# Hybrid decoder trunk on eight cores: the transposed copies of two projection outputs are sent through DRAM

## The chip, the cores and the metric

The kernel runs on the eight cores of one Trainium2 chip. Each core takes one of the eight batch rows (2048 positions of 1024 channels) through the whole two-layer trunk and exchanges nothing with the others. The metric is the device time of the slowest core, in microseconds. The engines are called as the profile calls them: PE (TensorE matmul), PEld (its weight loads), DVE (VectorE), ACT (ScalarE), POOL (GpSimd) and SP (SyncE, which here only issues transfers). A name with a q (SPq, ACTq) is that engine's instruction queue, where it issues DMAs and waits.

## What is computed

Cut to what matters here (the full reference runs the same layer twice and ends in one more RMSNorm):

```python
h = rms_norm(x, norm1)
z = h @ w_in                       # u_a 512 | v_b 2*512 | u_c 512 | gates 3*1024 channels
y_a = s5_mixer(u_a, ...)  @ ssm_w_proj    # 32 groups of 16 channels, 64 complex states each
y_b = conv_module(v_b, ...)               # GLU, causal depthwise convolution of 31 taps, LayerNorm, SiLU
y_c = pool_mixer(u_c, ...)                # means over 2, 4, 8, 16 positions, per 128 channels
merged = gates[0] * y_a + gates[1] * y_b + gates[2] * y_c
x = x + merged @ w_out
h = rms_norm(x, norm2)
x = x + (silu(h @ w_gate) * (h @ w_up)) @ w_down
```

## The kernel before

Activations lie with channels on the 128 partitions and positions along the free dimension, in four blocks `b` of 512 positions (two halves of 256). A matrix product of the input projection is a chain of eight 128x128 by 128x512 matmuls into one PSUM bank (`proj`, the matmul itself is line L922 in `chain`).

The three mixers want another layout. The state-space mixer reads `UD`, in which a partition is a position within a group of eight times a channel within a group of 16, and the pooling and convolution mixers read `UC` and `HC`, with 32 channels of each block on 32 partitions. So the output of the input projection is written by ACT (u and p, lines L1301 and L1319) or DVE (c, L1452) from PSUM to a staging tile `STG[k]` (128 partitions, 4 tiles m of 512 positions, bf16, 512 KB) and from there carried by DMA into rows: `u_rows` (L702 on SP, L1310 on ACT) into `UD`, `uc_rows` (L715) into `UC`, `hc` (L732) into `HC`. Every piece moved is 256 positions of bf16, 512 bytes. A u block takes 16 DMAs of 32 KB. In layer 0 SP issues all 16; in layer 1 SP and ACT issue eight each, ACT's standing in its own instruction stream between the PSUM evictions. A pool block takes 8 DMAs of 64 KB, all from SP, each to the partitions of one group.

The order of all work is one list written by `course()`; every engine goes through it in order and takes its own part. What touches the change, in each layer:

- u blocks 0 to 3 (in layer 0 between the setup of the state-space matrices on DVE; in layer 1 beside the second layer's first norm, whose last block, and the spill of that block of the residual to DRAM on SP, stand between u blocks 0 and 1);
- p blocks 0 and 1, c blocks 0 to 3, p blocks 2 and 3. Beside them runs the state-space mixer: `st1` (PE, L1008, reads all of `UD`, so it waits for every u block to be landed), then per part `scan` steps on DVE (L1449, L1673) with tables `TAB` that SP brings in (`tab_in`, L743 and L753);
- in layer 0 SP also writes the inner matrix of the mixer to DRAM in 32 small DMAs (`k_out`, L782) between `uc_rows` of p block 1 and the first `hc`;
- convolution blocks 0 and 1 (PE, L1081, weights in slots that POOL loads, L865), evicted by ACT to `CV` (L1364). `CV[1]` lies over `STG[2]` and `STG[3]`, so its first eviction waits until `hc` of c block 2 and `uc_rows` of p block 3 have left these tiles;
- `st2` of the four parts (PE, L1028 and L1032), which needs the banks of convolution block 1, `edge` (PE, L1050, which waits for all of `UC`), `pool` (PE, L1061) and the LayerNorm sums (`ln_stat`, L1096); then the rest of the layer, nearly all matmuls of L922.

Staging tiles are used again: c blocks 0 and 1 take over the tiles of u blocks 2 and 3, c blocks 2 and 3 those of c blocks 0 and 1, p block 3 that of c block 3, and the state tile `HPREV` lies over those of u blocks 0 and 1 and p blocks 0 and 1. Each reuse waits for the transfer out of the tile.

Weights come in 512 KB slots (`SLOT`, six of them, fp32 in DRAM and bf16 on chip), each loaded by POOL when the matmuls on the slot's previous content are done.

Of the kernel before, what the change touches and what calls it, by code (L numbers as in the profile page):

```python
# [12 lines left out]
NL = 2  # L13
# [446 lines left out]
def build_once(table):  # L460
# [16 lines left out]
    s_g = nc.dram_tensor("g_mid", [4, 8, 16, 8, 256], BF16, kind="Internal").ap()  # L477
    s_tab = nc.dram_tensor("tab_mid", [NL, 4, 128, 2, 4, 256], F32, kind="Internal").ap()
# [99 lines left out]
    def ds(name):  # L578

        if name not in DS:  # L580
            DS[name] = Tally(nc, "d_" + name, 16, table)
        return DS[name]
# [62 lines left out]

    def u_landed(e, l, b):

        for name in "uv"[:1 + l]:
            e.wait_ge(ds("%s%d_%d" % (name, l, b)).sem, ds("%s%d_%d" % (name, l, b)).at())

    def u_row(b, gg, h):

        f = 4 * h + b
        to = UD[16 * f:16 * f + 16].rearrange("p (m g) c -> p m g c", g=8)[:, :, gg]
        return to, STG[b][16 * gg:16 * gg + 16, :, 256 * h:256 * h + 256]
# [22 lines left out]
    def sync(e):  # L678
# [17 lines left out]
        def u_rows(l, b):  # L696
            t = ds("u%d_%d" % (l, b))
            e.wait_ge(A.sem, A.at("u", l, b, 3))
            for gg in range(8):
                for h in range(l, 2):  # L700
                    to, of = u_row(b, gg, h)
                    e.dma_start(out=to, in_=of).then_inc(t.sem, t.tick())  # L702

        def uc_rows(l, b):
            k = stage("p", b)[0]
            t = ds("stg%d" % k)
            if l == 0:
                for i in range(2):
                    e.wait_ge(ds("tab%d" % i).sem, ds("tab%d" % i).at(l, i))
            e.wait_ge(A.sem, A.at("p", l, b, 3))  # L710
            for gg in range(4):
                for a in range(2):
                    to = UC[32 * b:32 * b + 32, :, a, 2:258].rearrange("p (m g) c -> p m g c", g=4)[:, :, gg]
                    of = STG[k][32 * gg:32 * gg + 32][:, :, 256 * a:256 * a + 256]
                    e.dma_start(out=to, in_=of).then_inc(t.sem, t.tick("p", l, b))  # L715
# [183 lines left out]
    def tensor(e):  # L899
# [136 lines left out]
        def edge(l):  # L1036
# [4 lines left out]
            for b in range(NB):  # L1041
                t = ds("stg%d" % stage("p", b)[0])
                e.wait_ge(t.sem, t.at("p", l, b))
# [166 lines left out]
    def scalar(e):  # L1210
# [92 lines left out]
        def u_rows(l, b):  # L1303
            if l == 0:
                return
            t = ds("v%d_%d" % (l, b))
            e.wait_ge(A.sem, A.at("u", l, b, 3))
            for gg in range(8):
                to, of = u_row(b, gg, 0)
                e.dma_start(out=to, in_=of).then_inc(t.sem, t.tick())  # L1310

# [115 lines left out]
        def up(l, ci, fi, b):  # L1427
            if len(sg) > 1:
# [7 lines left out]
                     inside=inside, square=square, stat=stat, u=u, u_rows=u_rows, p=p, c=c, st2=st2,  # L1436
# [8 lines left out]
    def vector(e):  # L1445
# [160 lines left out]
        def c(l, b, m):  # L1606
            k, had = stage("c", b)
            if m == 0:
                if had[0] == "u":
                    u_landed(e, l, had[1])  # L1610
                else:
                    e.wait_ge(ds("stg%d" % k).sem, ds("stg%d" % k).at("c", l, had[1]))
            e.wait_ge(A.sem, A.at("cb", l, b, m))
            stt(STG[k][:, m], TG[(4 * b + m) % 3][:, :], 1.0, ps[:, bank("ca", l, b, m)], ALU.add,
                ALU.mult).then_inc(V.sem, V.tick("ca", l, b, m))

        def scan(l, pt, k):
# [35 lines left out]
            elif k == 8:  # L1653
                if pt > 1:
                    e.wait_ge(ds("stg%d" % (pt + 2)).sem, ds("stg%d" % (pt + 2)).at("p", l, pt - 2))
                else:
                    u_landed(e, l, pt)
# [243 lines left out]
```

## Time and profile before

| | us |
|---|---|
| median of two runs | 2047.7 (2047.35 to 2048.06) |
| profiled execution | 2046.5 |
| its span on the slowest core (7) | 2044.6 |
| spans of the eight cores | 2035.6 to 2044.6 |
| PE busy | 1947.6 (95%) |
| DVE, ACT, POOL busy | 997.6, 630.0, 156.1 |
| mean granted TensorE clock of core 7 | 0.988 of full |

The page is of core 7. All times in rows are microseconds from the start of its span. The span and the profiled execution's own time differ by 1.9 us, which lie around the instructions. A row of a timeline gives the start, the time taken, the engine and line, the operation, and in brackets how long the engine had been idle before and what released it.

### The profile page before, as it was taken

What the parts mean: (1) busy time and instruction counts of PE and PEld (TensorE: products, weight loads), DVE (VectorE), ACT (ScalarE), POOL (GpSimd) and SP (SyncE); (2) the same over time, 40 slices, a digit from 0 to 9 for tenths busy, and PEclk for the clock granted to TensorE, in tenths of its full rate; (3) what the DMA queues carried; (4) which work ended last, traced back from release to release, by engine and by line L of the source; (5) the groups of instructions that cost most, each with busy time, mean ns of one, the idle gap of its engine ahead of it and who ended that gap; (6) DMA issues with size and microseconds to landing.
All of it is one profiled execution on the core that took longest, in us unless ns stands there. A gap on an engine that the chain in (4) does not pass through costs nothing.

```text
span 2044.6 us, 29196 instructions; the slowest of 8 cores (2035.6 to 2044.6 us)
## 1 busy us (share of the span) xinstructions
PE 1947.6 (95%) x10484; PEld 884.6 (43%) x10484; DVE 997.6 (49%) x1437; ACT 630.0 (31%) x1040; POOL 156.1 (8%) x226
## 2 busy tenths in 40 slices
PE   4798999999999999999989999999999999999996
PEld 1344444444444444444434444444444444444442
DVE  6789564444554444422453886444446223133236
ACT  6423772222333103221332258222224110101123
POOL 1001000000220000000220000000012000000011
PEclk9999999999999999999999999999999999999998
DMA  8658641212432123232376784212252220312103
GB/s 227 143 94 145 126 99 31 41 27 37 144 63 41 32 43 73 62 74 41 95 192 119 145 161 86 60 21 42 42 145 42 42 42 6 68 32 52 32 10 165
DMA packets 80107, 160.52 MB, mean 79 GB/s; under 512 B 17632, under 2 KB 50784, under 8 KB 77152
## 3 DMA queue, kind: packets, MB, share of 16 engines
q0 software_dynamic: 22352, 80.19, 23.6%
q1 hardware_dynamic: 55056, 77.41, 12.8%
q8 instruction: 88, 1.44, 0.3%
q10 hardware_dynamic: 2560, 1.05, 0.3%
q14 instruction: 51, 0.42, 0.1%
HBM read 195.68 MB, written 27.39 MB: 109 GB/s over the span
## 4 chain that ended last, share of the span: by engine, by line
PE 82%; DVE 7%; ACT 3%; issue 3%; SPq 2%; ACTq 1%; POOL 1%; DMA 1%; DVEq 0%; POOLq 0%
PE ps L922 78%; DVE h L1452 2%; DVE tmp L1449 2%; PE ps L1081 2%; ACTq L1310 1%; SPq L782 1%; POOL sq L859 1%; PE ps L1061 1%; DVE tmp L1673 1%; ACT sq L1281 1%; SPq L715 1%; DVE x L1452 1%; SPq L702 1%; DVE hprev L1449 0%; PE ps L1096 0%
## 5 line engine op out<-in xcount | busy, mean ns | idle before, releaser
L922 PE MATMUL ps<-h,slot 128*128 128x512 bf16 x5376 | 1204.3, 381 | 13.7 <-DVE h L1452 6.6
L922 PEld LDWEIGHTS ps<-h,slot 128*128 128x128 bf16 x5376 | 526.2, 98 | 652.9 <-issue 28.8
L1449 DVE TENSOR_TENSOR actb<-ps,sgf 128x512 bf16<-128x512 f32 x176 | 121.5, 691 | 416.1 <-PE ps L922 395.9
L922 PE MATMUL ps<-actb,slot 128*128 128x512 bf16 x1408 | 305.9, 379 | 0.0
L1431 ACT ACTIVATE sgf<-ps 128x512 f32<-128x512 f32 x176 | 105.0, 597 | 628.0 <-PE ps L922 621.5
L1452 DVE SCALAR_TENSOR_TENSOR acc<-gt,ps 128x512 f32<-128x512 f32 x180 | 123.4, 687 | 238.2 <-PE ps L922 235.1
L1424 ACT ACTIVATE gt<-ps,hb 128x512 f32<-128x512 f32 x192 | 131.1, 687 | 332.9 <-PE ps L922 332.8
L922 PEld LDWEIGHTS ps<-actb,slot 128*128 128x128 bf16 x1408 | 137.8, 98 | 166.1
L865 POOL DMA_DIRECT2D slot<-wts x144 | 76.4, 533 | 1556.9 <-PE ps L922 1389.9
L1449 DVE TENSOR_TENSOR x<-ps,x 128x512 f32<-128x512 f32 x192 | 129.8, 688 | 130.4 <-PE ps L922 130.4
L1281 ACT ACTIVATE sq<-x 128x512 bf16<-128x512 f32 x160 | 94.1, 624 | 124.4 <-DVE x L1452 65.6
L1452 DVE SCALAR_TENSOR_TENSOR h<-x,cols_s,rs 128x512 bf16<-128x512 f32 x128 | 94.3, 807 | 64.3 <-ACT rs L1293 64.3
L922 PE MATMUL ps<-mg,slot 128*128 128x512 bf16 x512 | 114.9, 386 | 5.1 <-DVE mg L1452 5.1
L922 PE MATMUL ps<-g,slot 128*128 128x512 bf16 x384 | 94.0, 379 | 0.0
L859 POOL TENSOR_TENSOR sq<-sq 128x512 bf16<-128x512 bf16 x60 | 71.4, 1190 | 191.7 <-ACT sq L1281 191.0
L922 PEld LDWEIGHTS ps<-mg,slot 128*128 128x128 bf16 x512 | 50.7, 99 | 68.3 <-issue 10.1
L922 PE MATMUL ps<-yb,slot 128*128 128x512 bf16 x256 | 65.7, 379 | 1.0 <-DVE acce L1452 1.0
L922 PE MATMUL ps<-po,wpr 128*128 128x512 bf16 x256 | 65.7, 379 | 0.0
L922 PE MATMUL ps<-sq,onesb 128*128 128x512 bf16 x100 | 28.2, 418 | 38.3 <-ACT sq L1281 31.7
L1081 PE MATMUL ps<-hc,slot 128*32 128x512 bf16 x1152 | 63.7, 379 | 0.0
L922 PEld LDWEIGHTS ps<-g,slot 128*128 128x128 bf16 x384 | 37.3, 98 | 46.0 <-issue 1.7
L1452 DVE SCALAR_TENSOR_TENSOR x<-ps,x 128x512 f32<-128x512 f32 x64 | 41.2, 681 | 30.4 <-PE ps L922 30.4
(138 smaller groups left out, 1032.4 us busy)
## 6 DMA issues: line engine op xcount, KB each, us to landing
slot<-wts POOLq DMA_DIRECT2D x150, 512.0 KB, 7.1
x<-xT SPq DMA_DIRECT2D x16, 512.0 KB, 17.7
x<-xT SPq DMA_DIRECT2D x4, 2048.0 KB, 18.9
x_mid<-x SPq DMA_DIRECT2D x4, 2048.0 KB, 8.3
x<-x_mid SPq DMA_DIRECT2D x4, 2048.0 KB, 17.8
outT<-x SPq DMA_DIRECT2D x4, 2048.0 KB, 6.4
uc<-stg SPq DMA_DIRECT2D x64, 64.0 KB, 6.7
hc<-stg SPq DMA_DIRECT2D x32, 128.0 KB, 2.9
```

The source lines that it names most:

```text
L702: e.dma_start(out=to, in_=of).then_inc(t.sem, t.tick())
L715: e.dma_start(out=to, in_=of).then_inc(t.sem, t.tick("p", l, b))
L782: e.dma_start(out=s_k[16 * s:16 * s + 16, :, j, 16 * s:128], in_=KS[32 * j:32 * j + 16, :, 0:128 - 16 * s]).then_inc(t.sem, t.tick(l))
L859: e.tensor_tensor(out=SQ[:, kt - 1], in0=SQ[:, kt - 1], in1=SQ[:, kt], op=ALU.add).then_inc(G.sem, G.tick("pair", n, b))
L865: e.dma_start(out=slot(n)[:, :], in_=d_w[LOADS[n][0], LOADS[n][1]]).then_inc(t.sem, t.tick(n))
L922: ins = e.matmul(out, lhsT=a, rhs=b, start=k == 0, stop=k == len(pairs) - 1)
L1081: t = e.matmul(halves(ps[32 * gg:32 * gg + 32, i]), lhsT=w[:, (n % 64) * 32:(n % 64) * 32 + 32], rhs=taps(HC, 4, 4 * gg + m, a), start=a = ...
L1281: e.activation(out=SQ[:, kt], in_=X[:, b, kt], func=AF.Square).then_inc(A.sem, A.tick("square", n, b, kt))
L1424: e.activation(out=GT[i % 8][:, :], in_=ps[:, bank("gate", l, j, b, k)], func=AF.Tanh, bias=HB[:, l, k * 8 + j:k * 8 + j + 1], scale=0.5). ...
L1431: e.activation(out=SGF[len(sg) % 2][:, :], in_=ps[:, bank("upg", l, ci, fi, b)], func=AF.Silu).then_inc(A.sem, A.tick("upg", l, ci, fi, b))
L1449: return e.tensor_tensor(out=out, in0=a, in1=b, op=op)
L1452: return e.scalar_tensor_tensor(out=out, in0=a, scalar=s, in1=b, op0=op0, op1=op1)
```

## The change

`u_rows` and `uc_rows` now write the staging tile to a DRAM tensor in two DMAs of 256 KB each (one per half of the 512 positions), wait until both have landed, and read the rows back in two more DMAs of 256 KB into `UD` or `UC`. All of them are issued by SP, in both layers; ACT's `u_rows` is taken out. In layer 0 the wait of `uc_rows` for the two tables that lay over `UC` now stands between the writing and the reading DMAs. Waits that only need the staging tile to be free (`u_left`, and the semaphore `stg%d` of the p blocks) now go by the writing DMAs; `st1` (`u_landed`) and `edge` (`uc_in%d`) go by the reading ones.

```diff
+    s_u = nc.dram_tensor("u_mid", [NL, 8, 512, 256], BF16, kind="Internal").ap()
+    s_p = nc.dram_tensor("p_mid", [NL, NB, 2, 512, 256], BF16, kind="Internal").ap()
...
+    def u_left(e, l, b):
+
+        e.wait_ge(ds("u_out%d_%d" % (l, b)).sem, ds("u_out%d_%d" % (l, b)).at())
+
     def u_landed(e, l, b):
 
-        for name in "uv"[:1 + l]:
-            e.wait_ge(ds("%s%d_%d" % (name, l, b)).sem, ds("%s%d_%d" % (name, l, b)).at())
+        e.wait_ge(ds("u_in%d_%d" % (l, b)).sem, ds("u_in%d_%d" % (l, b)).at())
...
         def u_rows(l, b):
-            t = ds("u%d_%d" % (l, b))
+            t, r = ds("u_out%d_%d" % (l, b)), ds("u_in%d_%d" % (l, b))
             e.wait_ge(A.sem, A.at("u", l, b, 3))
-            for gg in range(8):
-                for h in range(l, 2):
-                    to, of = u_row(b, gg, h)
-                    e.dma_start(out=to, in_=of).then_inc(t.sem, t.tick())
+            for h in range(2):
+                e.dma_start(out=s_u[l, 4 * h + b].rearrange("(m p) c -> p m c", p=128),
+                            in_=STG[b][:, :, 256 * h:256 * h + 256]).then_inc(t.sem, t.tick())
+            e.wait_ge(t.sem, t.at())
+            for h in range(2):
+                f = 4 * h + b
+                e.dma_start(out=UD[16 * f:16 * f + 16], in_=s_u[l, f].rearrange("(q p) c -> p q c", p=16)
+                            ).then_inc(r.sem, r.tick())
 
         def uc_rows(l, b):
             k = stage("p", b)[0]
-            t = ds("stg%d" % k)
+            t, r = ds("stg%d" % k), ds("uc_in%d" % b)
+            e.wait_ge(A.sem, A.at("p", l, b, 3))
+            for a in range(2):
+                e.dma_start(out=s_p[l, b, a].rearrange("(m p) c -> p m c", p=128),
+                            in_=STG[k][:, :, 256 * a:256 * a + 256]).then_inc(t.sem, t.tick("p", l, b))
             if l == 0:
                 for i in range(2):
                     e.wait_ge(ds("tab%d" % i).sem, ds("tab%d" % i).at(l, i))
-            e.wait_ge(A.sem, A.at("p", l, b, 3))
-            for gg in range(4):
-                for a in range(2):
-                    to = UC[32 * b:32 * b + 32, :, a, 2:258].rearrange("p (m g) c -> p m g c", g=4)[:, :, gg]
-                    of = STG[k][32 * gg:32 * gg + 32][:, :, 256 * a:256 * a + 256]
-                    e.dma_start(out=to, in_=of).then_inc(t.sem, t.tick("p", l, b))
+            e.wait_ge(t.sem, t.at("p", l, b))
+            for a in range(2):
+                e.dma_start(out=UC[32 * b:32 * b + 32, :, a, 2:258], in_=s_p[l, b, a].rearrange("(q p) c -> p q c", p=32)
+                            ).then_inc(r.sem, r.tick(l))
...
-        def u_rows(l, b):
-            if l == 0:
-                return
-            t = ds("v%d_%d" % (l, b))
-            e.wait_ge(A.sem, A.at("u", l, b, 3))
-            for gg in range(8):
-                to, of = u_row(b, gg, 0)
-                e.dma_start(out=to, in_=of).then_inc(t.sem, t.tick())
```

In `edge` the wait is on `uc_in%d`; in DVE's `c` and `scan` the wait is `u_left` in place of `u_landed`.

## Rows read from the trace of the kernel before

**Rows 1.** The page: the chain that ended last, by engine.

```profile
PE 82%; DVE 7%; ACT 3%; issue 3%; SPq 2%; ACTq 1%; POOL 1%; DMA 1%; DVEq 0%; POOLq 0%
```

**Rows 2.** Timeline of PE, layer 1: u stage, first st1, first LayerNorm sum.

```profile
1060.71 8.79 PE L922 MATMUL ps<-h,slot 128*128 128x512 bf16 x40 [1.84 <-ACT rs L1290]
1073.38 15.66 PE L922 MATMUL ps<-h,slot 128*128 128x512 bf16 x64 [3.87 <-ACT stg L1301]
...
1099.86 1.06 PE L1008 MATMUL ps<-ud,w 128*64 128x256 bf16 x16
...
1202.29 1.88 PE L1096 MATMUL ps<-lt,onesf 128*128 128x512 f32 x2
```

**Rows 3.** Timeline of ACT, layer 1: its own row DMAs of one u block.

```profile
1063.37 8.94 ACTq L1310 DMA_DIRECT2D ud<-stg  x8
```

**Rows 4.** Timeline of PE, layer 0: first st1, inner matrix, second st2, first LayerNorm sum.

```profile
95.33 1.06 PE L1008 MATMUL ps<-ud,w 128*64 128x256 bf16 x16 [2.63 <-DMA ud<-stg]
...
103.59 1.07 PE L989 MATMUL ps<-wc,fbt 64*32 64x128 bf16 x64 [3.64 <-DVE wc L1449]
...
205.55 1.01 PE L1028 MATMUL ps<-ud,km 128*128 128x256 bf16 x4 [7.50 <-DVE lt L1449]
...
218.22 1.10 PE L1096 MATMUL ps<-lt,onesf 128*128 128x512 f32 x2 [0.33 <-ACT edge L1348]
```

**Rows 5.** Timeline of ACT: evictions of convolution block 1, layers 0 and 1.

```profile
202.35 2.42 ACT L1364 ACTIVATE cv<-ps,cols_s 128x512 f32<-128x512 f32 x4 [13.47 <-DMA uc<-stg]
1184.17 2.42 ACT L1364 ACTIVATE cv<-ps,cols_s 128x512 f32<-128x512 f32 x4 [5.50 <-DMA uc<-stg]
```

**Rows 6.** Stretches: us, busy of PE, PEld, DVE, ACT, POOL, granted clock, DMA share, GB/s.

```profile
1052.00:1067.00 15.00, 13.16 (x62) 5.84 (x61) 5.39 (x8) 3.92 (x7) 0.00 (x0) 1.00 1.07 203
1080.00:1100.00 20.00, 19.63 (x94) 8.68 (x93) 0.00 (x0) 6.63 (x12) 1.58 (x3) 1.00 1.00 189
179.50:201.50 22.00, 18.55 (x316) 8.90 (x313) 21.20 (x23) 3.35 (x5) 2.64 (x5) 0.97 1.05 193
1163.00:1190.00 27.00, 27.00 (x380) 13.18 (x377) 26.20 (x31) 9.52 (x16) 3.17 (x6) 1.00 1.05 195
204.00:210.00 6.00, 4.45 (x27) 2.15 (x28) 5.34 (x6) 4.28 (x8) 0.00 (x0) 0.50 0.12 20
```

**Rows 7.** DMA queues from 177 to 203 us: packets, MB, share of 16 engines.

```profile
q0 software_dynamic: 864, 3.15, 69.8%
q1 hardware_dynamic: 2304, 1.05, 17.9%
```

**Rows 8.** The same from 1194.5 to 1199 us, where SP writes g_mid to DRAM.

```profile
q1 hardware_dynamic: 1379, 0.63, 79.6%
```

**Rows 9.** The tile gr, 1195 to 1199 us: eight DMAs of 64 KB to DRAM.

```profile
DMA to landing us min/median/max: 2.0/2.1/2.2
```

**Rows 10.** Timeline of ACT, layer 0: the last eviction of the last u block.

```profile
81.50 0.60 ACT L1301 ACTIVATE stg<-ps 128x512 bf16<-128x512 f32 x1 [1.13 <-PE ps L922]
```

**Rows 11.** Timeline of DVE, layer 0: first scan step, first product of c block 2.

```profile
98.59 2.35 DVE L1449 TENSOR_TENSOR tmp<-tab,ps 128x1024 f32<-128x1024 f32 x2 [0.27 <-DMA tab<-ph]
140.99 0.69 DVE L1452 SCALAR_TENSOR_TENSOR stg<-tg,ps 128x512 bf16<-128x512 f32 x1 [2.05 <-DMA hc<-stg]
```

**Rows 12.** Timeline of SP, layer 0: rows of p blocks 0 and 1, then k_out.

```profile
101.53 13.23 SPq L715 DMA_DIRECT2D uc<-stg  x16
114.97 20.67 SPq L782 DMA_DIRECT2D k_mid<-ks  x32
```

**Rows 13.** The tile ud, 1082 to 1090 us: last u block of layer 1.

```profile
L1310 ACTq DMA_DIRECT2D ud<-stg x8: 595/628/953, 1082.9 to 1087.9; - x8
DMA to landing us min/median/max: 4.8/5.6/6.1
```

**Rows 14.** DMA issues of the page: all row DMAs of the c blocks.

```profile
hc<-stg SPq DMA_DIRECT2D x32, 128.0 KB, 2.9
```

**Rows 15.** The tile hc, 155.7 to 156.3 us: last two DMAs of c block 2.

```profile
DMA to landing us min/median/max: 8.1/11.4/14.7
```

More of the change, by code:

```diff
@@ L644, in stage @@
         return 2 + b % 2, ("u", 2 + b) if b < 2 else ("c", b - 2)
+    def u_left(e, l, b):
+        e.wait_ge(ds("u_out%d_%d" % (l, b)).sem, ds("u_out%d_%d" % (l, b)).at())
     def u_landed(e, l, b):
-        for name in "uv"[:1 + l]:
-            e.wait_ge(ds("%s%d_%d" % (name, l, b)).sem, ds("%s%d_%d" % (name, l, b)).at())
[L651 to L655, printed above, removed]
+        e.wait_ge(ds("u_in%d_%d" % (l, b)).sem, ds("u_in%d_%d" % (l, b)).at())
     def wrap_out(l, hq):
@@ L1041, in edge @@
             for b in range(NB):
-                t = ds("stg%d" % stage("p", b)[0])
-                e.wait_ge(t.sem, t.at("p", l, b))
+                e.wait_ge(ds("uc_in%d" % b).sem, ds("uc_in%d" % b).at(l))
             e.wait_ge(G.sem, G.at("uc_pad", l))
@@ L1435, in scalar @@
         parts = dict(z_dt=z_dt, z_mag=z_mag, turn_a=turn_a, turn_s=turn_s, z_sin=z_sin, z_cos=z_cos, z_fbt=z_fbt, in_mats=in_mats,
-                     inside=inside, square=square, stat=stat, u=u, u_rows=u_rows, p=p, c=c, st2=st2,
+                     inside=inside, square=square, stat=stat, u=u, p=p, c=c, st2=st2,
                      edge=edge, pool=pool, conv=conv, ln_sum=ln_sum, ln_stat=ln_stat, ln_rs=ln_rs, ln_apply=ln_apply,
@@ L1609, in c @@
                 if had[0] == "u":
-                    u_landed(e, l, had[1])
+                    u_left(e, l, had[1])
                 else:
@@ L1656, in scan @@
                 else:
-                    u_landed(e, l, pt)
+                    u_left(e, l, pt)
                 e.wait_ge(V.sem, V.at("scan", l, pt, 7))
```

## The prediction

> **What bounds the kernel now.** I read the page first: PE makes 82% of the chain that ended last [rows 1], and it is busy for 95% of the span. So time can be won or lost only where PE stands still, and the change can reach only the two stretches in which the rows are made, about 35 to 220 us and 1045 to 1205 us. There I went through the timeline of PE and looked at what ended each stop, then followed the late ones back through ACT, DVE and SP.
>
> In layer 1 PE loses 1.84 and 3.87 us in the u stage [rows 2], because ACT, which must free the banks, is issuing its half of the row DMAs (8.94 us for one block [rows 3]). PE also runs slowly after the long one: 64 matmuls take 15.66 us there, against 8.79 for 40, which would be 14.1 for 64 [rows 2]. Without these, `st1` would be reached at 1099.86 - 1.84 - 3.87 - 1.6 = 1092.6.
>
> In layer 0 the first `st1` waits 2.63 us for rows, but the inner matrix right behind it waits for DVE until 103.59 anyway [rows 4]. The costly stop comes late: ACT holds the evictions of convolution block 1 for 13.47 us until the rows of p block 3 have left their staging tile, at 202.35 [rows 5], the second `st2` starts at 205.55 [rows 4], and PE then runs at 0.50 of its clock up to 210 [rows 6]. The same wait is 5.50 us in layer 1, ended at 1184.17 [rows 5], and there it costs PE nothing.
>
> The view that decides is the stretches with the DMA share. In three of the four places where the change adds transfers the DMA engines have no room left: shares of 1.07, 1.00, 1.05 and 1.05 at 1052-1067, 1080-1100 (both the layer-1 u stage), 179.5-201.5 and 1163-1190 [rows 6]. What fills them is weights: 864 packets at 69.8% of 16 engines over 26 us [rows 7] is 0.698 x 16 x 26 / 864 = 336 ns a packet; 3.15 MB are six slots, so 144 packets or 3.0 us of all 16 engines a slot.
>
> **The price of a block.** On chip a piece costs 0.179 x 16 x 26 / 2304 = 32 ns; the 2304 packets are 2048 pieces and 16 more for each of 16 DMAs [rows 7]. Written to DRAM it costs 0.796 x 16 x 4.5 / 1379 = 42 ns [rows 8]. A u block has 1280 packets now, 2.6 us of all engines; a p block 1152, 2.3 us. After the change the writing takes 1056 packets x 42 / 16 = 2.8 us. Reading 512-byte pieces back from DRAM is in no row. I bound it by 32 ns, the on-chip piece, and by 84, twice the write, and take 42, the only row of such pieces with one end in DRAM: 2.8 us (2.1 to 5.5). A block goes from about 2.5 to 5.6 us: **+3 us of all DMA engines a block** (+2.3 to +6). Each direction also has a floor from issue to landing, 2.0 us for free engines [rows 9], and the two now stand one behind the other.
>
> **Issues.** SP's own time hardly changes: 16 or 8 issues at some 0.6 us become four, but SP now stands at the wait between. Behind that wait are queued, in layer 0, the tables, the rows of the p blocks, `k_out` and the first `hc`; in layer 1 the spill of the last residual block (POOL's next weights stand behind that), the next u block, `km_in` and the p rows.
>
> **Layer 0, first half: +2 us (-2.3 to +6).** The last u block is evicted at 82.1 [rows 10]. Two issues (1.2), the floor and 2.8 of transfer, twice, land its rows at 82.1 + 2 x 6.0 = 94.1; a slot of weights in the way adds up to 3.0. The old ones landed at 95.33 [rows 4]. PE's next stop, on DVE, covers the difference, and DVE wants what `st1` makes at 98.59 [rows 11]. The tables are then queued behind the last u block's reads, and the p rows behind the tables: out of p block 0, its reads, out of p block 1. The last waits for two slots of weights on the way, so I put its second issue of reads at 117 where the old rows ended at 114.8 [rows 12]. `k_out` starts 2 us later, `hc` with it, and DVE's wait at 140.99 (2.05 us, on just that [rows 11]) grows by 2; DVE has no idle time behind it to give them back. If SP is early instead, that wait and the 0.27 us before the first scan step go [rows 11]: -2.3.
>
> **Layer 0, end: +2.5 us (-7.5 to +8).** The engines were full until 201.5 [rows 6]. Two p blocks add 6 us of work, and the last turn from writing to reading happens after the weights are through and so costs one bare floor, 2: the last reads land at 209.5. The last writes, on which `CV[1]` waits, land 2.8 + 2.0 earlier, at 204.7, against 202.35. Everything from there to the first LayerNorm sum (15.9 us, 202.35 to 218.22 [rows 4, 5]) moves with it; `edge` comes 10 us after the eviction and finds its rows landed. The lower end is that the writes slip past the weights and PE's stop of 7.50 [rows 4] goes; the upper end is a read at 84 ns and a slot of weights more in the way.
>
> **Layer 1, u stage: +9 us (-8 to +24).** The stops of ACT go. But the last rows landed at about 1087.9 + 4.8 = 1092.7 [rows 13], with the engines full. Four blocks add 12 us of work; some 3 us fit in the gap between the two full stretches of rows 6; the last block's two turns find no weights to hide behind and cost 2 x 2.0 and an issue, 5 in all. 1092.7 + 12 - 3 + 5 = 1107, so PE, ready at 1092.6, stands for 14 us and starts `st1` 7 us later than at 1099.86. After so long a stop it restarts at 0.50 of the clock, as at 204-210 [rows 6]; I take 2 us. The lower end is that PE never waits, the upper end reads at 84 ns.
>
> What speaks for it is how rows fare beside a stream of weights. One row DMA of 128 KB lands in 2.9 us in the median [rows 14], but the last two of c block 2 took 8.1 and 14.7 [rows 15], beside the weights of the convolution. The two are 32 pieces on each engine, and (14.7 - 2.9) / 32 = 0.37 us a piece, just one packet of weights (336 ns) and one piece (32 ns). So rows get one piece through for each packet of weights, and the writes of a u block, 64 pieces on each engine, are done only after the 9 packets of every slot that is queued. The Trainium skill (DMA: Bandwidth & Descriptors, Queues, rings and completion order) says that an engine turns between its queues by whole packets, typically 9 to 17 descriptors, which would give the rows a larger share: 64 pieces in four to seven turns. By that rule the u stage would end some 5 us sooner and the sum below be 2062. The 0.37 us a piece of rows 15 speak against so large a share for rows.
>
> **Layer 1, end: +6 us (0 to +10).** Full from 1163 to 1190 [rows 6]; 6 us of work and one floor more put the last reads at 1198 and the last writes at 1193.2, against 1184.17 [rows 5]. This 9 us is partly free, as PE had other waits there (DVE's last scan). With layer 0's 15.9 us from eviction to LayerNorm sum the sum would start at 1193.2 + 15.9 = 1209, against 1202.29 [rows 2]: 6.8; I take 6. After it both layers are matmuls back to back, which hide nothing.
>
> **Sum.** 2 + 2.5 + 9 + 6 = +19.5 on 2046.5, the profiled execution, is 2066.0. The median of the runs is 1.2 above that execution: **2067 us, 1.0% slower.**
>
> **Rivals.** *The coalesced transfers win* (chance 0.22). If rows pass the weights freely, as the DMAs of rows 9 do at 2.1 us each, a block takes some 10 us out and back, next to PE's 7 us a block, SP is never late, and all stops go: 1.84 + 3.87 + 1.6 = 7.3 us in layer 1 [rows 2], 7.5 at the end of layer 0 and 2.3 in its first half. 2047.7 - 17.1 = **2031**. The full DMA shares of rows 6 speak against it; the 13.47 us of rows 5 are there to be won. The Trainium skill would have this one (the same page, Rules for kernel authors: coalesce small transfers, as under 64 KB one pays mostly overhead). The trace bears it out for SP's issues and not for its landings.
>
> *Reading 512-byte pieces costs twice the writing* (0.15). The reads of a block take 5.5 us in place of 2.8. Then the u stage of layer 1 loses 11 more, each end 2.7 more, and the first half of layer 0, where two u and p blocks and the tables stand in a row, 5 more: +21.4, **2089**. No row shows such a read. It decides as soon as a read takes longer than the write it follows.
>
> *Gains and losses cancel* (0.13): the u stage of layer 1 lands at 1099, as before, and the ends lose what ACT's stops gave: 2044 to 2054, **2049**.
>
> That the change does not do what it says can be left out: the diff has every DMA in it.
>
> **How the numbers follow.** The forecast has 0.50, and 2055 to 2080 as its own range. For 8 in 10 I go down to 2033, half of the first rival, and up to 2093, past the middle of the second. A measurement of this kernel can tell about 2% from no change, 2006.7 to 2088.7. Faster than that: 0.01, as even the first rival is at 0.8%. Slower: half of the second rival and the forecast's tail, 0.11. Within: 0.88.
>
> **What would show it.** In the changed profile: `ACTq` gone from the u stage of layer 1 and PE's stops on ACT with it; in their place one stop before the first `st1` of layer 1, ended by the reads into `ud`, of 10 to 20 us (none if the first rival holds, over 25 with the second). The eviction of convolution block 1 should be released by the writes to `p_mid` after 202.35 in layer 0, and some 9 us later than 1184.17 in layer 1, counted from `st1`. The DMA share should be full for longer in all four stretches, and the landing of the reads, in the issues view, tells 42 from 84 ns. I am wrong if rows and weights don't compete as rows 15 say, or if the reads have a price that no row shows.

## The result, and the profile after

The changed kernel takes 2093.8 us in the median, against 2048.7 for the kernel before on the same chip: a ratio of 1.0227, with a 95% interval from 1.0208 to 1.0247. **It is 2.3% slower**; 2067 was predicted, with a range up to 2093. The profiled execution took 2094.1 us; its slowest core is again core 7, with a span of 2092.1, 47.5 more than before. Line numbers below are those of the kernel that a row belongs to; they shift by a few. Rows of a run are of its slowest core, where nothing else is said. In some executions the cores of one die run at a lower clock and take longer; all ratios compare the others alone, and a time given in us for a later run is its ratio times 2048.7.

The page of the changed kernel, the chain that ended last by engine:

```profile
PE 81%; DMA 6%; DVE 5%; ACT 3%; issue 2%; SPq 2%; POOL 1%; DVEq 0%; ACTq 0%; POOLq 0%
```

Its DMA issues, those of the u and p blocks (KB each, median us from issue to landing):

```profile
u_mid<-stg SPq DMA_DIRECT2D x16, 256.0 KB, 10.2
ud<-u_mid SPq DMA_DIRECT2D x16, 256.0 KB, 6.4
p_mid<-stg SPq DMA_DIRECT2D x16, 256.0 KB, 9.2
uc<-p_mid SPq DMA_DIRECT2D x16, 256.0 KB, 4.5
```

DMA has 6% of the chain, against 1% [rows 1]. By these medians the writes take longer than the reads, where the prediction took the two as equal; what stands beside them has a part in that, as shown below. Timeline of PE in the changed kernel, layer 0 and then layer 1:

```profile
100.46 1.92 PE L1013 MATMUL ps<-ud,w 128*64 128x256 bf16 x16 [7.46 <-DMA ud<-u_mid]
...
188.37 15.78 PE L1085 MATMUL ps<-hc,slot 128*32 128x512 bf16 x288
221.14 1.01 PE L1033 MATMUL ps<-ud,km 128*128 128x256 bf16 x4 [14.82 <-ACT cv L1359]
...
233.21 1.10 PE L1100 MATMUL ps<-lt,onesf 128*128 128x512 f32 x2 [0.33 <-ACT edge L1343]
...
1068.96 38.15 PE L927 MATMUL ps<-h,slot 128*128 128x512 bf16 x176
1136.06 1.92 PE L1013 MATMUL ps<-ud,w 128*64 128x256 bf16 x16 [28.95 <-DMA ud<-u_mid]
...
1249.63 1.10 PE L1100 MATMUL ps<-lt,onesf 128*128 128x512 f32 x2 [0.33 <-ACT edge L1343]
```

The stops that ACT made in layer 1 [rows 2] are gone: 176 matmuls run without one. Behind them PE now stands for 28.95 us. In layer 0 the first `st1` comes 5.1 us later than in [rows 4], the convolution 8.3 later (180.09 before), and the second `st2` has stood 14.82 us, not 7.50. ACT says why, with the same rows as [rows 5]:

```profile
217.95 2.42 ACT L1359 ACTIVATE cv<-ps,cols_s 128x512 f32<-128x512 f32 x4 [20.80 <-DMA p_mid<-stg]
...
1233.96 2.42 ACT L1359 ACTIVATE cv<-ps,cols_s 128x512 f32<-128x512 f32 x4 [17.54 <-DMA p_mid<-stg]
```

It waits for the **writes** of p block 3 to DRAM, which is all that frees the staging tile. The u stage of layer 1 is read on SP's timeline:

```profile
1069.04 1.37 SPq L699 DMA_DIRECT2D u_mid<-stg  x2
1083.59 0.85 SPq L704 DMA_DIRECT2D ud<-u_mid  x2
1084.53 0.43 SPq L824 DMA_DIRECT2D x_mid<-x  x1
1085.06 1.61 SPq L699 DMA_DIRECT2D u_mid<-stg  x2
1097.04 0.85 SPq L704 DMA_DIRECT2D ud<-u_mid  x2
1097.98 4.51 SPq L699 DMA_DIRECT2D u_mid<-stg  x2
1121.21 0.85 SPq L704 DMA_DIRECT2D ud<-u_mid  x2
1122.15 0.98 SPq L699 DMA_DIRECT2D u_mid<-stg  x2
1128.93 0.85 SPq L704 DMA_DIRECT2D ud<-u_mid  x2
```

From one block's writes to the next block's are 16.0, 12.9 and 24.2 us; PE makes a block in some 7. So the rows fall behind from the first block on. Only block 3's writes had neither weights nor the spill beside them: block 0's went out 2.4 us behind four weight loads (POOL, 1064.50), block 1's right behind the spill of the residual (`x_mid`), block 2's beside four more loads. Stretches of the changed kernel, with columns as in [rows 6]: the first trip to DRAM, the writes of block 2, those of block 3, its reads.

```profile
1064.00:1079.00 15.00, 15.00 (x71) 6.86 (x70) 5.39 (x8) 6.09 (x10) 2.66 (x5) 1.00 0.78 116
...
1098.00:1121.00 23.00, 9.11 (x43) 3.92 (x40) 0.00 (x0) 4.27 (x6) 1.32 (x3) 0.81 0.82 147
1121.00:1129.00 8.00, 0.00 (x0) 0.00 (x0) 0.69 (x1) 0.00 (x0) 0.00 (x0) 0.50 0.89 131
1129.00:1137.00 8.00, 0.94 (x10) 0.96 (x12) 0.00 (x0) 0.00 (x0) 0.00 (x0) 0.50 0.98 182
```

In the first two of them the DMA share is lower than before (0.78 and 0.82 against 1.07 and 1.00), though twice as much is to be moved; from 1064 to 1136 as a whole it is 0.84. The clock stands at 0.50, its lower level, while PE waits; the first `st1` takes 1.92 us at it, against 1.06.

How weights come to stand beside block 2 shows on POOL, which waits for the spill that SP issues behind block 0's reads. First the kernel before, then the changed one, where the spill's end comes 6.5 us later, counted from ACT's first u eviction (1047.74 before, 1063.18 here):

```profile
1074.32 0.53 POOL L872 DMA_DIRECT2D pt<-ptaps  x1 [23.10 <-DMA x_mid<-x]
```

```profile
1096.23 0.53 POOL L877 DMA_DIRECT2D pt<-ptaps  x1 [29.57 <-DMA x_mid<-x]
...
1097.21 1.05 POOL L870 DMA_DIRECT2D slot<-wts  x2
1100.75 0.53 POOL L870 DMA_DIRECT2D slot<-wts  x1 [2.48 <-PE ps L927]
1104.20 0.53 POOL L870 DMA_DIRECT2D slot<-wts  x1 [2.93 <-PE ps L927]
```

Four loads are released from 1097.21 on, beside the reads of block 1 (issued at 1097.04) and the writes of block 2 (1097.98). The two reads land after 10.5 and 22.1 us, the two writes after 18.5 and 22.7; all four together, then block 3's writes, issued when these loads were through, and its reads:

```profile
DMA to landing us min/median/max: 10.5/20.3/22.7
...
DMA to landing us min/median/max: 4.4/6.1/6.2
...
DMA to landing us min/median/max: 4.5/5.5/6.5
```

(The second line holds block 2's reads too, 4.4 and 6.1; block 3's writes took 6.1 and 6.2.) So reads beside the loads were slow as well, which the medians of the page hide. Cores differ by up to 18 us in span here, by 9 before, so I read four stages on the timelines of all eight cores, in one execution of each kernel. Where the interval of a run reaches into that of the changed kernel (hold_two, half_write, one_kb, kout_first), the readings below go by these stages and not by the ratio. Medians in us: the start of the first convolution in layer 0 (A); from there to the first LayerNorm sum (B); in layer 1 from ACT's first u eviction to the first `st1` (C), and from that `st1` to the first LayerNorm sum (D).

| kernel | A | B | C | D | ratio to before, 95% interval |
|---|---|---|---|---|---|
| before | 179.4 | 37.7 | 51.0 | 102.4 | 1 |
| changed | 186.6 | 44.1 | 68.3 | 112.6 | 1.0227 (1.0208 to 1.0247) |
| u_only | 182.4 | 39.1 | 68.8 | 104.7 | 1.0120 (1.0104 to 1.0136) |
| p_only | 184.6 | 43.7 | 51.2 | 110.7 | 1.0107 (1.0089 to 1.0125) |
| writes_ahead | 186.8 | 45.7 | 58.0 | 112.2 | 1.0180 (1.0160 to 1.0200) |
| weights_late | 186.4 | 45.6 | 56.2 | 114.8 | 1.0163 (1.0142 to 1.0185) |
| hold_two | 186.0 | 43.6 | 60.8 | 110.7 | 1.0184 (1.0151 to 1.0216) |
| half_write | 187.7 | 44.9 | 64.0 | 111.8 | 1.0207 (1.0177 to 1.0237) |
| one_kb | 185.7 | 43.0 | 67.9 | 109.3 | 1.0177 (1.0146 to 1.0208) |
| no_wait | 178.8 | 43.1 | 57.7 | 109.6 | 1.0122 (1.0102 to 1.0143) |
| kout_first | 183.0 | 44.2 | 67.4 | 111.6 | 1.0202 (1.0187 to 1.0217) |
| writes_first | 186.4 | 39.7 | 69.9 | 106.3 | 1.0150 (1.0128 to 1.0172) |
| repaired | 184.2 | 40.2 | 46.2 | 110.0 | 1.0063 (1.0045 to 1.0081) |
| repaired_one_kb | 182.0 | 36.2 | 45.5 | 108.3 | 1.0024 (1.0012 to 1.0036) |
| pool_rows | 178.7 | 35.7 | 43.9 | 102.4 | **0.9966** (0.9953 to 0.9978) |
| pool_swap | 184.8 | 30.6 | 43.9 | 106.2 | 0.9982 (0.9971 to 0.9992) |

The four losses of the changed kernel are 7.2, 6.4, 17.3 and 10.2 by these medians: 41 of the 45 us.

### The profile page after: what moved, and what is told of

Read it like the earlier page. It is cut to its first block, busy times and chain, and to the rows that moved or that the text cites. A ratio compares the mean times of both kernels' runs of the same rounds, so it can differ in the third digit from the quotient of the medians.

```text
span 2092.1 us, 29072 instructions; the slowest of 8 cores (2074.3 to 2092.1 us)
## 1 busy us (share of the span) xinstructions
PE 1948.3 (93%) x10484; PEld 885.0 (42%) x10484; DVE 997.5 (48%) x1437; ACT 630.5 (30%) x1040; POOL 156.1 (7%) x226
## 3 DMA queue, kind: packets, MB, share of 16 engines
q1 hardware_dynamic: 71952, 86.84, 15.2%
## 4 chain that ended last, share of the span: by engine, by line
PE 81%; DMA 6%; DVE 5%; ACT 3%; issue 2%; SPq 2%; POOL 1%; DVEq 0%; ACTq 0%; POOLq 0%
PE ps L927 77%; DMA u_mid<-stg 3%; DMA p_mid<-stg 2%; DVE h L1447 2%; PE ps L1085 2%; DVE tmp L1444 1%; SPq L787 1%; PE ps L1065 1%; POOL sq L864 1%; ACT sq L1285 1%; DMA ud<-u_mid 1%; DVE x L1447 1%; DVE tmp L1668 0%; ACT po L1342 0%; PE ps L1013 0%
## 5 line engine op out<-in xcount | busy, mean ns | idle before, releaser
L927 PEld LDWEIGHTS ps<-mg,slot 128*128 128x128 bf16 x512 | 50.8, 99 | 68.3 <-issue 10.3
## 6 DMA issues: line engine op xcount, KB each, us to landing
u_mid<-stg SPq DMA_DIRECT2D x16, 256.0 KB, 10.2
```

The lines of the kernel that those rows point to most:

```text
L927: ins = e.matmul(out, lhsT=a, rhs=b, start=k == 0, stop=k == len(pairs) - 1)
```

## The experiments

Theory T1: what a block costs is its **turns**, write, wait, read, one behind the other on SP, and weights that stand beside the writes. Rivals: T2, pieces read back from DRAM are dear in themselves; T3, u and p blocks cost only together; T4, layer 0's first half loses at the first `st1` alone; T5, the amount of transfer work, or of a write's own bytes, sets it; T6, the weight loads queued beside a write set its landing.

**Each half of the change alone.** u_only keeps the old `uc_rows`, p_only the old `u_rows` on SP and ACT:

```diff
     # u_only, uc_rows
-            for a in range(2):
-                e.dma_start(out=s_p[l, b, a]..., in_=STG[k]...)
-            e.wait_ge(t.sem, t.at("p", l, b))
-            for a in range(2):
-                e.dma_start(out=UC[...], in_=s_p[l, b, a]...)
+            for gg in range(4):
+                for a in range(2):
+                    e.dma_start(out=to, in_=of).then_inc(t.sem, t.tick("p", l, b))
```

> The u rows go through DRAM, the pool rows on chip as before. Theory T1 (each block's round trip is serial, writes, wait, reads, and behind weights the writes get only one piece through per weights packet, so the engines stand idle at every turn; the loss stands where the round trip stands): layer 1's first state group starts some 75 us after its u projection, as in the changed kernel (54 before), layer 0's k_out starts within 2 us of before (115), the end of layer 0 is as before; loss 22 + 1 to 4, about 2073 us (2068 to 2078). Rival T2 (pieces that are read back are dear in themselves, wherever they stand): the same 75 us, with reads of 10 us and more in every block, those without weights beside them too. Rival T3 (the loss is made by u and pool blocks together, through SP's order): the first state group at under 65 us, about 2058 us.

> The pool rows go through DRAM, the u rows on chip as before, ScalarE's half in layer 1 too. T1: the losses of the pool blocks stay: layer 0's first half +8 (k_out starts at about 122 against 115), its end +7, layer 1's end +10; layer 1's first state group 54 us after the u projection as before; about 2072 us (2064 to 2077), and the losses of this run and of the run with only the u rows add up to the 45 us of the whole change within 5. T3 (u and pool together): the two losses add up to under 35 us or over 55.

Measured: 1.0120 and 1.0107, that is 24.6 and 21.9 us on 2048.7, 46.5 in sum, as much as the whole change. T3 falls: the losses add up. C is lost by the u rows, B and D by the p rows; A is shared (3.0 and 5.2, where T1 had put all of its 8 on the p rows). SP's arrival at `k_out` is late by both as well: 116.9 with u alone, 118.9 with p alone, 120.5 in the changed kernel, against 114.2, in the medians of the cores. T2 wanted reads of 10 us and more in every block; in the changed kernel those without loads beside them took 4.4 to 6.5, so in that form it falls.

**The turns.** writes_ahead issues u block b+1's writes before it waits for block b:

```diff
             for h in range(2):
                 e.dma_start(out=s_u[l, 4 * h + b]...)
-            e.wait_ge(t.sem, t.at())
-            ... reads of block b
+            for bb in ([b] if l == 0 else [b - 1] * (b > 0) + [3] * (b == 3)):
+                e.wait_ge(t.sem, t.at())      # of block bb
+                ... reads of block bb
```

> The changed kernel, but in layer 1 SP issues the writes of u block b+1 before it waits for those of block b and reads block b. T1 (the turns write, wait, read leave engines idle): the DMA share in the u stage has no more stretches at 0.1 to 0.6, the first state group starts 5 to 12 us sooner, about 2085 us (2080 to 2090). T2 (the reads, or the amount of DMA work, are the limit): the first state group moves by under 3 us, about 2093 us.

Measured: C is 58.0, 10.3 us less, and the ratio 1.0180 (2085.6 us). Nothing was taken away but the order: the same writes, reads and weights. T2 gave under 3 us. The DMA engines are now full: their share is 1.02 from 1070 to 1118, against 0.88 from 1070 to 1136 in the changed kernel. Order alone gave back over half of stage C's loss. It is not only the turns, though: the spill and the loads behind it go out earlier as well (1070.26 and 1090.11 on core 7, against 1084.53 and 1097.21), and this run doesn't part the two.

no_wait takes the wait away altogether, in both layers: the reads take zeros from another DRAM array, so the result is not the trunk's and only the time is of use:

```diff
-            e.wait_ge(t.sem, t.at())
-                e.dma_start(out=UD[16 * f:16 * f + 16], in_=s_u[l, f]...)
+                e.dma_start(out=UD[16 * f:16 * f + 16], in_=s_z...)      # and so in uc_rows
```

> The changed kernel, but the reads take their rows from a DRAM array of zeros, so that SP need not wait for the writes (the u and pool rows are zeros; every transfer, byte and piece stays). T1 (the serial turns write, wait, read): layer 1's first state group 15 to 22 us sooner after the u projection than in the changed kernel (55 to 60 us against 74.9), the ends of both layers and layer 0's first half as before within 3 us, together about 2058 us (2050 to 2068). T2 (the reads, or the doubled amount of DMA work, are the limit): the first state group at 65 us or later, and 2075 us or more.

Measured: 1.0122, 2073.7 us, between what T1 and T2 said. A is as before (178.8), C 10.6 us better where T1 had 15 to 22, and B and D keep 5.4 and 7.2 of their losses, where it had them within 3 us of before. T1 in the form "the waits alone" falls for the ends. SP's timeline at the end of layer 0 shows what is left there:

```profile
177.78 1.01 SPq L720 DMA_DIRECT2D uc<-z_mid  x2
180.66 14.42 SPq L714 DMA_DIRECT2D p_mid<-stg  x2
195.23 9.34 SPq L720 DMA_DIRECT2D uc<-z_mid  x2
```

SP takes 14.42 us to issue two writes, with block 2's transfers ahead of them and weights beside. I took it that the writes that ACT waits for are late by what stands ahead of them, and the next run moves that.

writes_first issues the writes of p block 3 ahead of the reads of p block 2 in both layers:

```diff
             e.wait_ge(A.sem, A.at("p", l, b, 3))
             ... writes of block b
-            e.wait_ge(t.sem, t.at("p", l, b))
-            ... reads of block b
+            for bb in ([b] if b < 2 else [2, 3] * (b == 3)):
+                ... wait for and read block bb
```

> The changed kernel, but SP issues the writes of pool block 3 before the reads of pool block 2, in both layers. T1 (what the ends lose is that block 3's writes stand behind block 2's wait and reads): ScalarE's wait for the writes of block 3 at the end of layer 0 shortens by 10 us and more, the ends lose 0 to 4 us in place of 6.7 and 9.6, about 2080 us (2076 to 2086). T5 (the amount of transfer work beside the conv weights sets it): block 3's writes are issued sooner and land within 3 us of where they did; 2090 to 2096 us.

Measured: B loses 2.0 and D 3.9 in place of 6.4 and 10.2; 1.0150, 2079.4 us. ACT's wait in layer 0 is 15.2 us in place of 20.2 in the medians of the cores, so it shrank by 5 and not by the 10 expected; in layer 1 it is 3.4 in place of 15.7, as in the kernel before (3.4):

```profile
211.29 2.42 ACT L1361 ACTIVATE cv<-ps,cols_s 128x512 f32<-128x512 f32 x4 [15.64 <-DMA p_mid<-stg]
...
1214.17 1.26 ACT L1361 ACTIVATE cv<-ps,cols_s 128x512 f32<-128x512 f32 x2 [2.76 <-DMA p_mid<-stg]
```

kout_first puts `k_out` ahead of p block 1 in layer 0:

```diff
+            if what == "uc_rows" and at == [0, 1]:
+                continue
             parts[what](*at)
+            if what == "k_out" and at == [0]:
+                uc_rows(0, 1)
```

> The changed kernel, but in layer 0 SP issues k_out before pool block 1's transfers. T1 (SP, standing at its waits, holds what is queued behind): k_out starts at about 108 us in place of 122.9, TensorE's stop at 150 us (4.4) shrinks to under 1, 3 to 5 us gained: about 2090 us. Rival T4 (layer 0's first half loses its 8.3 us at the first state group alone, which waits 7.5 us for u block 3's rows): unchanged within 1.5 us, about 2094.

Measured: `k_out` at 108.52, A 3.6 us less (183.0), 1.0202, 2090.1 us. T4 falls for that half of the loss. Of the other 3.6 us the first `st1` has 2.6 (97.9 against 95.3 in the median).

**What makes writes slow beside weights.** The time from the issue of u block 2's writes to that of block 3's is 22.2 us in the changed kernel (median of the cores). weights_late holds the four loads until block 3's rows have landed, hold_two only the later two:

```diff
         def load(n, key):
             e.wait_ge(P.sem, P.at(*key))
+            if key in (("u", 1, 3, 1), ("u", 1, 3, 3), ("p", 1, 1, 1), ("p", 1, 1, 3)):
+                u_landed(e, 1, 3)
```

> The changed kernel, but GpSimd holds the four weight loads that it would issue at about 1097 to 1104 us until the rows of u block 3 have landed, so that blocks 2 and 3 have no weights beside them. T1: blocks 2 and 3 take about 9 + 5 us of writes and reads each in place of 22 + 7, the first state group starts 13 to 18 us sooner; the loads come later, and a later matmul may wait up to 5 us for them; about 2082 us (2078 to 2090). T2 (the reads are dear in themselves): the first state group moves by under 5 us, and the total is 2092 to 2099.

Measured: block 2 takes 10.0 us, C is 12.1 less (13 to 18 were expected, under 5 by T2) and D 2.2 more, of which PE's waits for the held weights are 1.3 in the median; 1.0163, 2082.1 us.

Then the write itself. one_kb writes each block in one transfer of 1 KB pieces, half as many, with the same bytes:

```diff
-            for h in range(2):
-                e.dma_start(out=s_u[l, 4 * h + b].rearrange("(m p) c -> p m c", p=128),
-                            in_=STG[b][:, :, 256 * h:256 * h + 256])...
+            e.dma_start(out=s_u[l, b].rearrange("(m p) c -> p m c", p=128), in_=STG[b][:, :])...
```

> The changed kernel, but each block is written to DRAM by one transfer of pieces of 1 KB (both halves of a channel together) in place of two of 512 bytes; the reads stay at 512 bytes. Half as many pieces are written, the bytes are the same. T1 (behind weights the queue passes one piece per weights packet): the writes of u block 2, 18.5 and 22.7 us in the changed kernel, take some 10 to 13, layer 1's first state group comes 8 to 18 us sooner, about 2075 us (2066 to 2084). T5 (bytes, or the reads, set it): the writes land within 2 us of where they did, 2090 to 2096 us.

Measured: block 2 takes 22.4 us (13.0 to 27.1 on the eight cores), C 67.9: nothing gained where T1 expected it. On the slowest core that one write was on its way for 25.5 us. The run's ratio, 1.0177, fell where T1 put it, but by other stages (D is 3.3 better) and with an interval that touches that of the changed kernel. **One piece a packet of weights**, which the prediction read from [rows 14, 15], is refuted as the price of these writes; block 1's reads, as many pieces again, also went through in the same 24 us. That left bytes or weights. half_write writes half of each u block, and zeros are read for the rest, so that again only the time is of use:

```diff
     # half_write, layer 1
-            for h in range(2):
+            for h in range(2 - l):
                 e.dma_start(out=s_u[l, 4 * h + b]...)
```

> The changed kernel, but in layer 1 only the first half of each u block is written to DRAM; the rows of the other half are read from zeros. Half the pieces and half the bytes are written beside the same weights. In the changed kernel, by the median of eight cores, 22 us pass from the issue of block 2's writes, which go beside weights, to the issue of block 3's; without weights beside them 10. T5 (the writes' own bytes): block 2 takes 13 to 16 us and the first state group comes 8 to 14 us sooner. Rival T6 (the weight loads queued beside them set when the writes land, whatever their size): block 2 takes 19 to 23 us; the first state group comes 2 to 6 us sooner, through the blocks without weights.

> The changed kernel, but GpSimd holds two of the four weight loads that stand beside u blocks 2 and 3 (the later two) until block 3's rows have landed. T6: block 2 takes 13 to 17 us in place of 22 (10 with all four held), the first state group comes 5 to 9 us sooner. T5 (the writes' own bytes): 19 us or more, the first state group under 3 us sooner.

Measured: with half the bytes block 2 still takes 19.4 us (12.3 to 21.1 on the eight cores) and C is 4.3 less; with half the weights it takes 14.4 (13.2 to 15.6) and C is 7.5 less. Both come out as T6 said: no loads 10.0, two 14.4, four 22.2. What the write itself carries matters less. How little isn't settled: block 1's reads, 512 KB, stood in the same queue in all these runs, so half_write and one_kb took away only a quarter of the row bytes or pieces beside the loads. SP's timeline of half_write (its core 4) has the one small write of block 2 and, 21.06 us later, block 3's:

```profile
1094.48 2.47 SPq L700 DMA_DIRECT2D u_mid<-stg  x1
...
1115.54 0.44 SPq L700 DMA_DIRECT2D u_mid<-stg  x1
```

**All of it, and a better kernel.** repaired has the edits of writes_ahead, weights_late, kout_first and writes_first; repaired_one_kb has the 1 KB writes too.

> The changed kernel with all four changes of order together: in layer 1 the writes of u block b+1 ahead of the wait for block b and GpSimd's four weight loads held to the end of the u rows, in layer 0 k_out ahead of pool block 1, at both ends the writes of pool block 3 ahead of block 2's reads. T1 (order on SP and weights beside): 4 + 13 + some 16 to 20 us gained, about 2060 us (2052 to 2068). T5 (the second trip of every block costs its transfer time wherever it stands): 2072 us or more.

> All four changes of order, and the writes in pieces of 1 KB. T1 with one piece per weights packet: 5 to 10 us under the run with the order alone, 2048 to 2058 us, level with the kernel before within half a per cent. T5: within 3 us of the run with the order alone.

Measured: 1.0063 (2061.6 us) and 1.0024 (2053.6). Order alone, that of the weight loads with it, takes back 33.6 of the 46.5 us that the ratios give. Stage C is 46.2, *less* than before's 51.0, since ACT issues nothing (43.9 for rows kept on chip, in pool_rows below). Part of that is moved and not won: D is 110.0, 3.7 more than in writes_first, and PE waits 2.5 us there for the held loads, in the median. What stays is at the ends. In repaired, where the writes come first, PE waits in layer 1 for the reads, which now come last (9.75 us on the core shown, 4.4 in the median):

```profile
1207.94 0.65 PE L1064 MATMUL ps<-uc,ident_s 128*32 128x4 bf16 x64 [9.75 <-DMA uc<-p_mid]
```

The 1 KB pieces do help there (B 36.2 against 40.2), where they did nothing beside the four loads; why in the one place and not in the other wasn't settled.

Last, what the changed kernel had shown by the way, that PE runs without a stop when ACT issues nothing, on the kernel before. pool_rows gives ACT's row DMAs to POOL:

```diff
     # scalar: u_rows taken out; gpsimd:
+        def u_rows(l, b):
+            ... the same eight DMAs
     # course, layer 1
-            put("pt_in", l)
-            put("uc_pad", l)
-            put("hc_pad", l)
             drain(blocks("u", l, (1, 2, 3)))
+            put("pt_in", l)
+            put("uc_pad", l)
+            put("hc_pad", l)
```

> A candidate: the kernel before (all transfers on chip), with layer 1's 32 u transfers of ScalarE's queue issued by GpSimd, whose pool-tap load and two pads move behind them. If ScalarE's 26 us of issuing is what stops TensorE in this stage (1.84 and 3.87 us, and the restarts at the lower clock), these stops go and 4 to 8 us are gained: 2041 to 2045 us. Rival: GpSimd's transfers queue behind its weight loads, the rows of the last block land later than the first state group needs them, and the gain is under 2 us or a loss.

Measured: **0.9966, 2041.7 us, faster than both kernels**, by a third of a per cent against the one before. C is 43.9 on every one of the cores (49.0 to 52.9 before). PE and POOL (two rows of each) in that run:

```profile
1054.59 38.15 PE L931 MATMUL ps<-h,slot 128*128 128x512 bf16 x176
1092.67 1.06 PE L1017 MATMUL ps<-ud,w 128*64 128x256 bf16 x16
```

```profile
1069.84 4.03 POOL L899 DMA_DIRECT2D ud<-stg  x8 [2.87 <-ACT stg L1310]
...
1076.80 4.07 POOL L899 DMA_DIRECT2D ud<-stg  x8 [0.20 <-issue]
```

Eight issues cost POOL 4 us, where ACT took up to 8.94 [rows 3]. pool_swap also exchanges the staging tiles of p blocks 2 and 3, so that `CV[1]` waits for block 2:

```diff
-            return (4, 5, 6, 3)[b], ("c", 3) if b == 3 else None
+            return (4, 5, 3, 6)[b], ("c", 3) if b == 2 else None
```

> The same candidate, and pool blocks 2 and 3 change their staging buffers, so that the second convolution result, which takes the room of one of them, waits for the rows of block 2 and not of block 3. If that wait (ScalarE's 13.5 us at 202 us) makes TensorE's stop of 7.5 us in layer 0, about 4 us more are gained: 2037 to 2042 us. Rival: block 2's staging now waits for the gate rows of block 3 and stops TensorE as long, or the scan's last products (203.3 us) hold the second state group anyway: no more gain than the candidate before, within 2 us.

Measured: 0.9982, 2045.0 us. The rival was right in its cause, and the loss was more than it said: against pool_rows B gains 5.1, but D loses 3.8 and A 6.1, as ACT's first eviction of p block 2 now waits for rows of c block 3:

```profile
173.63 0.60 ACT L1319 ACTIVATE stg<-ps 128x512 bf16<-128x512 f32 x1 [9.34 <-DMA hc<-stg]
```

## Why the prediction was wrong, step by step

On core 7, whose rows the sum was made from, the four terms were +2, +2.5, +9 and +6; they measured +8.3, +6.7, +20.8 and +11.1. (By the medians of the cores: 7.1, 6.4, 17.3 and 10.2.)

- **What bounds the kernel, and the signs: right.** The loss stands in the four places named, and each has the sign given. PE lost its stops on ACT, as foreseen, and `k_out`, the spill and POOL's weights, which the prediction listed behind SP's wait, are what was late.
- **The step that failed: "Four blocks add 12 us of work; some 3 us fit in the gap between the two full stretches of rows 6; the last block's two turns find no weights to hide behind and cost 2 x 2.0 and an issue, 5 in all."** It added engine work as if the engines stayed full from block to block, and charged the bare turns to the last block alone. In fact every block pays them, since SP issues block b+1's writes only after block b's reads. The DMA share fell (0.78, 0.82) where it was to stay full. writes_ahead gave back 10.3 of stage C's 17.3 us, no_wait 10.6. In writes_ahead the engines are full (1.02), and C is 7.0 above before, just what the prediction had for the first `st1`: its sum of work fits the kernel that keeps the engines busy, which the changed one does not. That the two agree so closely may be luck.
- **Layer 0's first half was another step: "Two issues (1.2), the floor and 2.8 of transfer, twice".** u block 3's writes left at 82.5, as soon as it was evicted, and its reads landed at 100.4: 18 us, where 2 x 6.0 were put. Two loads were issued at 77.13 and 82.26; why each way took 9.6 and 8.4 us no run shows. `k_out` came 8 us later on core 7 and not 2; put first (kout_first), it gave back half of the loss.
- **The weights beside the writes: listed, and not priced.** The prediction saw that POOL's next weights stood behind the spill; that their release at 1097 would meet block 2's writes it did not follow. weights_late and hold_two put 12.1 and 7.5 us on it. The two remedies add up: 10.3 and 12.1 are 22.4, and repaired has 22.1. That is more than the loss of 17.3, as before's stage C itself holds some 7 us of ACT's stops (51.0 against 43.9 in pool_rows).
- **0.37 us a piece: the number fitted, the mechanism didn't.** 64 pieces an engine would be 23.7 us, and block 2's writes took up to 22.7. But block 1's reads passed in the same time, 128 pieces an engine in all, and half the pieces in the write took as long in the median. What fits better is the end of that sentence, that rows are done only after the slots queued beside them: four loads add 12.2 us, some 3 a load, near the 3.0 us of all engines that the prediction worked out for a slot. No run here shows that this is how it comes about.
- **The ends.** "Two p blocks add 6 us of work" priced block 3's writes as work; they stood behind block 2's wait and reads (in layer 0 evicted by 189.13, issued at 198.46), and writes_first took back 4.4 and 6.3 us by order alone. That "the writes slip past the weights" did not happen.
- **The rivals.** The second one's time (2089) was nearest, and its sign, a stop of over 25 us, came. Its mechanism did not: free of weights the reads took 4.5 to 6.5 us where the writes before them took 6.1 and 6.2, and in the page 6.4 against 10.2. A sign that two mechanisms share decides nothing. The first rival contradicted itself: "a block takes some 10 us out and back, next to PE's 7 us a block, SP is never late" lets a queue that works one block at a time fall 3 us behind at each. The Trainium skill's rule behind that rival (DMA: Bandwidth & Descriptors, Rules for kernel authors: coalesce small transfers) brought nothing here as the change applied it: a u block's transfers went from 16 of 32 KB to four of 256 KB, and the time rose by 45 us, as the larger ones make two trips, one behind the other; the same transfers in a better order (repaired) lost 13. Another section of the same page of the Trainium skill (Anatomy of one DMA — SWDGE (gpsimd) path) puts about 2 us of fixed cost on a DMA that GpSimd issues, most of it waiting for the target's receipt. The DMAs of [rows 9], issued by SP, agree: 2.0 to 2.2 us in all. By that figure a way out and back has some 4 us of it, an estimate.
- **The range** ended at 2093, a little past the second rival's 2089. The upper bounds of the four terms (6, 8, 24 and 10) add up to 48 us, some 2096. The range left that sum out, though the four rest on one assumption; all four missed upward.

## What to carry to other kernels

A transfer split into a write, a wait and a read cost its whole latency per block here, as the next block's write was issued only behind the wait: compare the out-and-back time with the rate at which blocks are made, before any bandwidth is counted. When a queue has such a wait, follow what it holds up one engine further (here spill, POOL, weights) to the transfers it will then collide with. And look at what else an issuing engine has to do: taking 32 issues from the engine that evicts PSUM, and giving them to one that is busy for 8% of the span, was worth more than any way of moving the data tried here.

## What the runs showed of the hardware

Writes to DRAM beside weight loads landed later with every load: from block 2's writes to block 3's 10.0 us with no load beside them, 14.4 with two, 22.2 with four, and 19.4 with four and half the bytes in the writes, 22.4 with four and half the pieces. Reads back from DRAM did so too: 10.5 and 22.1 us beside four loads, 4.5 and 6.5 without. On-chip rows beside weights landed in 4.8 to 6.1 us before [rows 13]; that stretch had other loads, so the two aren't a clean pair. From 1098 to 1121 the engines were 0.82 busy at 147 GB/s, against 0.98 at 254 GB/s from 1085 to 1097: they moved less for each share of busy time. Which part of a write waits, its data or the confirmation, no run here shows.
